# Split products of a decoder step with both the moving operand and the output addressed from the last column to the first

## The chip, the cores and the metric

The kernel runs as one program on 1 core of one Trainium2 chip. The time is the device time of one execution in microseconds (us). Three executions of the kernel before gave 1012.27, 1013.05 and 1013.24 us, median 1013.05 us. The profile shown below is of one further execution of the same kernel.

## What is computed

One inference step of a decoder trunk of two layers for 264 tokens: 256 of a new sequence (the prompt) and 8 single tokens of a decode batch. The model width is 1024, the inner width of the feed-forward part is 2816. All inputs, weights and results are float32.

```python
for li in range(DEPTH):                       # DEPTH = 2
    x = x + 0.5 * swiglu(rmsnorm(x, norm_ffn1[li]), ffn1_w_gate[li], ffn1_w_up[li], ffn1_w_down[li])
    h = rmsnorm(x, norm_mix[li])
    if li % 2 == 0:   # HGRN2 heads || gated DeltaNet heads, one input and one output projection
        y, ... = even_mixer(h, ...)
    else:             # causal pooling over windows 2/4/8/16, a linear map per group
        y, ... = pool_mixer(h, ...)
    x = x + y
    x = x + 0.5 * swiglu(rmsnorm(x, norm_ffn2[li]), ffn2_w_gate[li], ffn2_w_up[li], ffn2_w_down[li])
y = rmsnorm(x, final_norm)

def swiglu(h, wg, wu, wd):
    return (jax.nn.silu(h @ wg) * (h @ wu)) @ wd
```

So there are four feed-forward parts (FFN 0 to 3), an even mixer between FFN 0 and FFN 1, and an odd mixer between FFN 2 and FFN 3. Besides `y` the step returns the recurrent states.

## The kernel before, in words

Everything is held transposed: channels on the 128 partitions, the 264 tokens (`TOK`) along the free dimension. A large product `h @ w` is cut into blocks of 128 x 128 weights; the weights are the stationary operand of TensorE, the 264 token columns are the moving operand, and the result goes to 264 columns of a PSUM bank (`ps[:, d, 0:TOK]`, eight banks of 512 columns).

To keep near float32 accuracy with the fp32r format, each operand is split in a high and a low part: `w_hi` and `w_lo` for the weights, `x_hi`/`x_lo`, `xw_hi`/`xw_lo` or `a_hi`/`a_lo` for the activations. The helper `three` (lines 1782 to 1788) issues the three matmuls of one split product: high weights by high activations (L1786), high weights by low activations (L1787), low weights by high activations (L1788). All three add to the same 264 columns of PSUM, and each has a weight load of its own. Every large product of the program goes through `three`: 7488 matmuls in all.

The weights pass through a ring. SyncE loads a slot of 128 x 1024 float32 from HBM into `raw`, ScalarE rounds it to `w_hi` (L599), VectorE writes the remainder to `w_lo` (L1253), and TensorE uses the slot in 24 matmuls and counts it in the semaphore `used`. There are four slots of `raw` and four of `w_hi`/`w_lo`; the two engines work three slots ahead of TensorE.

An FFN has 44 slots of gate and up weights (`blk`, `blk_slot`, in which the moving operand is `xw_hi`/`xw_lo`) and then 22 slots of down weights. The down part is issued by `down(f, ds)`: row `f` of the 22 rows of activations `a_hi`/`a_lo` is multiplied with slot `f` of the weights for the eight output tiles `ds`, one PSUM bank each. Rows 2 to 17 run in a loop of two turns over eight rows (L1895), with the row picked by a register; the rest is written out. Each row of `a_hi`, `a_lo`, `xw_hi` and `xw_lo` is 320 elements apart from the next (`ROW`, 1280 bytes) with 264 used; the rows of `x_hi` and `x_lo`, which the even mixer's projections use, are 264 elements (1056 bytes) apart.

The order of the work on every engine is written out by hand, and semaphores tie the engines together.

Of the kernel before, what the change touches and what calls it, by code (L numbers as in the profile page):

```python
# [32 lines left out]
P = 128  # L33
EPS = 1e-6
PROMPT, NSAMP = 256, 8
TOK = PROMPT + NSAMP
CH = PROMPT // P
D, DFF = 1024, 2816
KD, KF = D // P, DFF // P
# [36 lines left out]
def build(nc, A, O_):  # L76
# [8 lines left out]
    with ctx:  # L85
        def sb(name, shape, dt=F32, on=None):
            return (on or ctx).enter_context(nc.sbuf_tensor(name, shape, dt))
# [33 lines left out]
        with ExitStack() as ffn_space:  # L121
            padding("a_hi_start", 8, ffn_space)
            a_hi = sb("a_hi", [P, KF, ROW], F32R, ffn_space)[:, :, 0:TOK]
            padding("a_lo_start", 0, ffn_space)
            a_lo = sb("a_lo", [P, KF, ROW], F32R, ffn_space)[:, :, 0:TOK]
# [81 lines left out]
        ps = ctx.enter_context(nc.psum_tensor("ps", [P, 8, 512], F32))  # L207
# [41 lines left out]
        def banks_of(n, b):  # L249

            g = 4 * (b % 2) + (2 if n == 3 else 0)
            return g, (g + 2) % 8
# [9 lines left out]
        def v(base, i, per):  # L262
            return base if i is None else base + i * per
# [1515 lines left out]
        def _(pe):  # L1779
            mm = nc.tensor.matmul  # L1780

            def three(out, s, c0, hi, lo, first, last):

                wh = w_hi[:, s % SPL, c0:c0 + P]
                wl = w_lo[:, s % SPL, c0:c0 + P]
                mm(out, wh, hi, start=first, stop=False)  # L1786
                mm(out, wh, lo, start=False, stop=False)  # L1787
                return mm(out, wl, hi, start=False, stop=last)  # L1788

            def blk_slot(s, half, banks, i=None, k_wait=None, hi=x_hi, lo=x_lo, order=range(KD)):  # L1790

                pe.wait_ge(lo_done, v(s + 1, i, 8))
                for k in order[4 * half:4 * half + 4]:
                    if k_wait:
                        pe.wait_ge(*k_wait(k))
                    for j in range(2):
                        ins = three(ps[:, banks + j, 0:TOK], s, k % 4 * BLK + j * P, hi[:, k, :], lo[:, k, :],
                                    k == order[0], k == order[-1])
                ins.then_inc(used, 1)
                return ins  # L1800

            def xw_slot(s, half, banks, n=None, i=None):

                order = ORDER5 if n == 5 else range(KD)
                blk_slot(s, half, banks, i, n is not None and (lambda k: (xwlo_done, 8 * n + order.index(k) + 1)),
                         *parts(n), order)

            def norm(n):

                alone = range(POOLED[n], KD)  # L1810
                for z in alone:
                    pe.wait_ge(sq_done, 8 * n + z + 1)
                    mm(ps[:, sum_bank(n), 0:TOK], mean_w[:, :], hn[:, tile_of(n, z), :], start=z == alone[0], stop=False)
                pe.wait_ge(pooled, n + 1)
                mm(ps[:, sum_bank(n), 0:TOK], mean_w[:, :], hn[:, tile_of(n, 0), :], start=not alone, stop=True)\
                    .then_inc(ss_done, 1)

            def first_slots(s, banks, n):
                pe.wait_ge(x_done, 8 * (n - 1) + banks + 2)
                xw_slot(s, 0, banks, n)  # L1820
                xw_slot(s + 1, 1, banks, n)
                norm(n)

            def opening(banks):

                def by_quarters(s, half, bank):
                    for k in range(4 * half, 4 * half + 4):
                        pe.wait_ge(*((lo_done, s + 1) if k % 4 == 3 else (st("lo_part"), 3 * s + k % 4 + 1)))
                        pe.wait_ge(xwlo_done, k + 1)
                        for j in range(2):  # L1830
                            ins = three(ps[:, bank + j, 0:TOK], s, k % 4 * BLK + j * P, xw_hi[:, k, :], xw_lo[:, k, :],
                                        k == 0, k == 7)
                    ins.then_inc(used, 1)

                by_quarters(0, 0, banks)
                by_quarters(1, 0, banks + 2)
                by_quarters(2, 1, banks)
                xw_slot(3, 1, banks + 2)
                norm(0)

            def ffn(n):
                s0, b0, nn = S_FFN[n], NB * n, FFN_NORM[n]

                def blk(b, i=None):
                    s = s0 + 4 * (b - b0)
                    banks, up_banks = banks_of(n, b - b0)
                    if n == 3 and b == b0:
                        pe.wait_ge(prod_done, b)
                        pe.wait_ge(x_done, 8 * 4 + 2)
                        xw_slot(s, 0, banks, 5)  # L1850
                        pe.wait_ge(x_done, 8 * 4 + 4)
                        xw_slot(s + 1, 0, up_banks, 5)
                        xw_slot(s + 2, 1, banks, 5)
                        norm(5)
                        xw_slot(s + 3, 1, up_banks, 5)
                        return
                    if b == b0:
                        first_slots(s, banks, nn)
                    else:
                        xw_slot(s, 0, banks, None, i)  # L1860
                        xw_slot(s + 1, 1, banks, None, i)
                    if b:
                        pe.wait_ge(prod_done, v(b, i, 2))
                    if b == b0:
                        pe.wait_ge(x_done, 8 * nn)
                    xw_slot(s + 2, 0, up_banks, None, i)
                    xw_slot(s + 3, 1, up_banks, None, i)

                if n:
                    blk(b0)  # L1870
                else:
                    opening(0)
                with pe.Fori(0, NB // 2) as i:
                    blk(b0 + 1, i)
                    blk(b0 + 2, i)
                s1 = s0 + 4 * NB

                def down(f, ds, i=None):

                    hi, lo = (a_hi[:, f, :], a_lo[:, f, :]) if i is None else \  # L1880
                        [a[:, bass.ds(i * 8 + f, 1), :].rearrange("p a t -> p (a t)") for a in (a_hi, a_lo)]
                    for d in ds:
                        ins = three(ps[:, d, 0:TOK], s1 + f, d * P, hi, lo, f == 0, f == KF - 1)
                    return ins

                pe.wait_ge(lo_done, s1 + 2)
                pe.wait_ge(alo_done, b0 + NB - 1)
                free, last = ((6, 7, 0, 1), range(2, 6)) if n == 3 else (range(4, 8), range(4))
                down(0, free)  # L1890
                down(1, free)
                pe.wait_ge(prod_done, b0 + NB)
                down(0, last).then_inc(used, 1)
                down(1, last).then_inc(used, 1)
                with pe.Fori(0, 2) as i:  # L1895
                    for f in range(2, 10):
                        pe.wait_ge(lo_done, v(s1 + f + 1, i, 8))
                        down(f, range(8), i).then_inc(used, 1)
                for f in range(18, KF - 2):
                    pe.wait_ge(lo_done, s1 + f + 1)  # L1900
                    down(f, range(8)).then_inc(used, 1)

                pe.wait_ge(lo_done, s1 + KF)
                pe.wait_ge(alo_done, b0 + NB)
                for d in range(KD):
                    ins = down(KF - 2, [d])
                    if d == KD - 1:
                        ins.then_inc(used, 1)
                    down(KF - 1, [d]).then_inc(res_done if d < KD - 1 else used, 1)
# [3 lines left out]
            for _ in range(WARM):  # L1913
                mm(ps[:, 0, 0:P], mean_w[:, :], mean_w[:, :], start=True, stop=True)
            ffn(0)
            even_tensor(pe, mm, three, blk_slot, first_slots, xw_slot)
            ffn(1)
            ffn(2)
            odd_tensor(pe, mm, three, first_slots, xw_slot)
            ffn(3)  # L1920
# [26 lines left out]
            for z in (6, 0, 7):  # L1947
                ins = mm(ps[:, 6, 0:NSAMP], mean_w[:, :], hn[:, z, PROMPT:TOK], start=z == 6, stop=z == 7)
# [221 lines left out]
```

## Time and profile before

| | |
|---|---|
| median of three executions | 1013.05 us |
| the profiled execution's own time | 1012.74 us |
| its span, first to last instruction | 1011.0 us |
| granted TensorE clock | 0.999 of full |
| PE busy | 1002.0 us (99%) |
| PEld (weight loads) busy | 990.2 us (98%) |
| VectorE busy | 665.2 us (66%) |
| ScalarE busy | 510.1 us (50%) |
| DMA | 176 GB/s mean |

```text
span 1011.0 us, 21425 instructions
## 1 busy us (share of the span) xinstructions
PE 1002.0 (99%) x8382; PEld 990.2 (98%) x8382; DVE 665.2 (66%) x896; ACT 510.1 (50%) x716; POOL 97.9 (10%) x158
## 2 busy tenths in 40 slices
PE   9999999999999999999999999999999999999998
PEld 8999999999999989999999999999999999999998
DVE  6766564588887877766664495666546986666543
ACT  7544443476784646444443474444436364444334
POOL 6800000010021202000000020000001020000001
PEclk9999999999999999999999999999999999999999
DMA  7665566555453525655556556556654536556551
GB/s 255 198 204 185 183 211 206 194 169 169 145 166 115 164 80 167 207 168 183 191 177 196 179 173 211 188 170 209 190 179 144 168 126 210 167 187 191 184 186 44
DMA packets 49749, 177.90 MB, mean 176 GB/s; under 512 B 5944, under 2 KB 5960, under 8 KB 49680
## 3 DMA queue, kind: packets, MB, share of 16 engines
q1 hardware_dynamic: 46224, 165.50, 50.9%
q0 software_dynamic: 3184, 11.35, 3.7%
q8 instruction: 36, 0.59, 0.2%
q10 hardware_dynamic: 288, 0.32, 0.1%
q14 instruction: 17, 0.14, 0.0%
HBM read 171.19 MB, written 6.52 MB: 176 GB/s over the span
## 4 chain that ended last, share of the span: by engine, by line
PE 92%; DVE 4%; ACT 2%; issue 1%; DMA 1%; POOL 0%; SPq 0%; DVEq 0%; ACTq 0%; POOLq 0%
PE ps L1786 29%; PE ps L1787 28%; PE ps L1788 28%; PE ps L1612 1%; DVE w_lo L1253 1%; DMA raw<-in_ffn_w_gate 1%; DVE PT L1212 1%; PE ps L1622 0%; PE ps L1585 0%; ACT xw_hi L609 0%; PE ps L1652 0%; PE ps L1591 0%; POOL hn L1977 0%; ACT w_hi L599 0%; DVE xw_lo L1274 0%
## 5 line engine op out<-in xcount | busy, mean ns | idle before, releaser
L599 ACT CAST w_hi<-raw 128x1024 fp32r<-128x1024 f32 x309 | 322.5, 1049 | 413.8 <-PE ps L1788 411.8
L1253 DVE TENSOR_TENSOR w_lo<-raw,w_hi 128x1024 fp32r<-128x1024 f32 x309 | 374.8, 1229 | 183.4 <-ACT w_hi L599 182.5
L1786 PE MATMUL ps<-xw_hi,w_hi 128*128 128x264 f32 x1472 | 417.7, 284 | 1.7 <-DVE w_lo L1253 1.4
L1787 PE MATMUL ps<-xw_lo,w_hi 128*128 128x264 f32 x1472 | 416.0, 283 | 0.0
L1788 PE MATMUL ps<-xw_hi,w_lo 128*128 128x264 f32 x1472 | 416.0, 283 | 0.0
L1786 PEld LDWEIGHTS ps<-xw_hi,w_hi 128*128 128x128 f32 x1472 | 276.6, 188 | 3.8 <-DVE w_lo L1253 2.2
L1787 PEld LDWEIGHTS ps<-xw_lo,w_hi 128*128 128x128 f32 x1472 | 276.7, 188 | 0.1
L1788 PEld LDWEIGHTS ps<-xw_hi,w_lo 128*128 128x128 f32 x1472 | 276.7, 188 | 0.0
L1786 PE MATMUL ps<-a_hi,w_hi 128*128 (+1 forms) x704 | 198.9, 283 | 0.0
L1787 PE MATMUL ps<-a_lo,w_hi 128*128 (+1 forms) x704 | 198.9, 283 | 0.0
L1788 PE MATMUL ps<-a_hi,w_lo 128*128 (+1 forms) x704 | 198.9, 283 | 0.0
L1787 PEld LDWEIGHTS ps<-a_lo,w_hi 128*128 128x128 f32 x704 | 132.3, 188 | 0.0
L1788 PEld LDWEIGHTS ps<-a_hi,w_lo 128*128 128x128 f32 x704 | 132.3, 188 | 0.0
L1786 PEld LDWEIGHTS ps<-a_hi,w_hi 128*128 128x128 f32 x704 | 132.3, 188 | 0.0
L1304 DVE TENSOR_TENSOR pr<-sg,ps 128x528 f32<-128x528 f32 x44 | 31.0, 704 | 113.0 <-PE ps L1788 112.8
L1786 PE MATMUL ps<-x_hi,w_hi 128*128 128x264 f32 x320 | 92.9, 290 | 0.6 <-DVE x_lo L1137 0.6
L1787 PE MATMUL ps<-x_lo,w_hi 128*128 128x264 f32 x320 | 91.3, 285 | 0.0
L1788 PE MATMUL ps<-x_hi,w_lo 128*128 128x264 f32 x320 | 91.1, 285 | 0.0
L1977 POOL TENSOR_TENSOR hn<-hn 128x264 f32<-128x264 f32 x44 | 38.4, 872 | 541.9 <-ACT hn L604 539.4
L1786 PEld LDWEIGHTS ps<-x_hi,w_hi 128*128 128x128 f32 x320 | 60.4, 189 | 2.9 <-issue 1.8
L1787 PEld LDWEIGHTS ps<-x_lo,w_hi 128*128 128x128 f32 x320 | 60.2, 188 | 0.0
L1788 PEld LDWEIGHTS ps<-x_hi,w_lo 128*128 128x128 f32 x320 | 60.2, 188 | 0.0
(365 smaller groups left out, 755.8 us busy)
## 6 DMA issues: line engine op xcount, KB each, us to landing
raw<-in_ffn_w_up SPq DMA_DIRECT2D x88, 512.0 KB, 4.2
raw<-in_ffn_w_down SPq DMA_DIRECT2D x88, 512.0 KB, 4.2
raw<-in_ffn_w_gate SPq DMA_DIRECT2D x87, 512.0 KB, 4.3
raw<-in_w_in_even SPq DMA_DIRECT2D x32, 512.0 KB, 3.3
raw<-in_w_out_even SPq DMA_DIRECT2D x8, 512.0 KB, 3.7
raw<-in_pool_w_in SPq DMA_DIRECT2D x8, 512.0 KB, 3.8
out<-SBUFS POOLq DMA_DIRECT2D x4, 512.0 KB, 3.5
x<-in_x SPq DMA_DIRECT2D x4, 264.0 KB, 5.2
```

The lines of the kernel that those rows point to most:

```text
L599: nc.scalar.copy(w_hi[:, w % SPL, :], raw[:, w % RAW, :]).then_inc(hi_done, 1)
L1212: link(V.tensor_tensor(dst[:, pair, lo:end], src[:, pair, lo:end], src[:, pair, lo - back:end - back], ALU.add))
L1253: nc.vector.tensor_tensor(w_lo[:, w % SPL, :], raw[:, w % RAW, :], w_hi[:, w % SPL, :].bitcast(F32), ALU.subtract).then_inc(lo_done, 1)
L1304: nc.vector.tensor_tensor(pr[:, :, :], sg[:, :, :], ps[:, st4:st4 + 2, 0:TOK], ALU.mult)\
L1612: ins = mm(psC[:, i, :], KS[:, i * P:(i + 1) * P], (QG if r else QP)[:, i * P:(i + 1) * P], start=True, stop=True)
L1786: mm(out, wh, hi, start=first, stop=False)
L1787: mm(out, wh, lo, start=False, stop=False)
L1788: return mm(out, wl, hi, start=False, stop=last)
L1977: ins = G.tensor_tensor(acc, acc, hn[:, tile_of(n, z), :], ALU.add)
```

## The change

Two edits. In `three`, the output and the two moving operands are turned around before the three matmuls: column 263 is read first and written first, column 0 last. Since input and output are turned alike, each result stays at its place. It holds for all 7488 matmuls of the helper. In the down part of an FFN, the loop of two turns is written out: `down` loses its register index, and rows 2 to 19 are issued one after the other.

```diff
@@ -1783,6 +1783,7 @@
 
                 wh = w_hi[:, s % SPL, c0:c0 + P]
                 wl = w_lo[:, s % SPL, c0:c0 + P]
+                out, hi, lo = out[:, ::-1], hi[:, ::-1], lo[:, ::-1]
                 mm(out, wh, hi, start=first, stop=False)
                 mm(out, wh, lo, start=False, stop=False)
                 return mm(out, wl, hi, start=False, stop=last)
@@ -1875,12 +1876,10 @@
-                def down(f, ds, i=None):
-
-                    hi, lo = (a_hi[:, f, :], a_lo[:, f, :]) if i is None else \
-                        [a[:, bass.ds(i * 8 + f, 1), :].rearrange("p a t -> p (a t)") for a in (a_hi, a_lo)]
+                def down(f, ds):
+
                     for d in ds:
-                        ins = three(ps[:, d, 0:TOK], s1 + f, d * P, hi, lo, f == 0, f == KF - 1)
+                        ins = three(ps[:, d, 0:TOK], s1 + f, d * P, a_hi[:, f, :], a_lo[:, f, :], f == 0, f == KF - 1)
                     return ins
@@ -1892,11 +1891,7 @@
                 down(1, last).then_inc(used, 1)
-                with pe.Fori(0, 2) as i:
-                    for f in range(2, 10):
-                        pe.wait_ge(lo_done, v(s1 + f + 1, i, 8))
-                        down(f, range(8), i).then_inc(used, 1)
-                for f in range(18, KF - 2):
+                for f in range(2, KF - 2):
                     pe.wait_ge(lo_done, s1 + f + 1)
                     down(f, range(8)).then_inc(used, 1)
```

TensorE's program at the entry of the down loop of FFN 0 before (a row is line, operation, output and inputs; `a_hi` and `a_lo` are the split activations):

```order
L1788 MATMUL ps<-a_hi,w_lo 128x264
L1895 UNCONDITIONAL_BRANCH
L1895 ISA
L1786 ISA
L1786 MATMUL ps<-a_hi,w_hi 128x264
L1787 REGISTER_ALU
L1787 MATMUL ps<-a_lo,w_hi 128x264
L1788 MATMUL ps<-a_hi,w_lo 128x264
```

The same place now, where every line number is one higher:

```order
350 L1787 MATMUL ps<-a_hi,w_hi 128x264
351 L1788 MATMUL ps<-a_lo,w_hi 128x264
352 L1789 MATMUL ps<-a_hi,w_lo 128x264
353 L1787 MATMUL ps<-a_hi,w_hi 128x264
354 L1788 MATMUL ps<-a_lo,w_hi 128x264
355 L1789 MATMUL ps<-a_hi,w_lo 128x264
```

The branch, the loop's set-up and the instructions that work out the row's address are gone; the matmuls stand as they stood.

The end of that loop before:

```order
L1788 MATMUL ps<-a_hi,w_lo 128x264
L1895 REGISTER_ALU
L1895 COMPARE_AND_BRANCH
L1786 MATMUL ps<-a_hi,w_hi 128x264
L1787 MATMUL ps<-a_lo,w_hi 128x264
```

The counter and the branch go too. TensorE's program grows from 3926 to 4586 rows since each loop body stands twice; the matmuls executed stay the same, in the same order. The programs of VectorE and ScalarE are the same as before.

## Rows read from the trace of the kernel before

**Rows 1.** The page: busy time, share of the span, instructions.
```profile
PE 1002.0 (99%) x8382; PEld 990.2 (98%) x8382; DVE 665.2 (66%) x896; ACT 510.1 (50%) x716; POOL 97.9 (10%) x158
```

**Rows 2.** The page's chain that ended last: share of the span by engine.
```profile
PE 92%; DVE 4%; ACT 2%; issue 1%; DMA 1%; POOL 0%; SPq 0%; DVEq 0%; ACTq 0%; POOLq 0%
```

**Rows 3.** The page's groups: line, engine, shapes, count | busy, mean ns | idle before.
```profile
L1786 PE MATMUL ps<-xw_hi,w_hi 128*128 128x264 f32 x1472 | 417.7, 284 | 1.7 <-DVE w_lo L1253 1.4
L1786 PE MATMUL ps<-a_hi,w_hi 128*128 (+1 forms) x704 | 198.9, 283 | 0.0
L1786 PE MATMUL ps<-x_hi,w_hi 128*128 128x264 f32 x320 | 92.9, 290 | 0.6 <-DVE x_lo L1137 0.6
```

**Rows 4.** FFN 0 to 3, busy (x instructions): PE, PEld, DVE, ACT, POOL; PEclk, DMA, GB/s.
```profile
40.00:200.00 160.00, 160.00 (x1321) 160.00 (x1320) 92.66 (x137) 69.00 (x78) 12.98 (x33) 1.00 0.61 196
420.00:580.00 160.00, 160.00 (x1335) 160.00 (x1334) 91.51 (x94) 67.98 (x74) 0.00 (x0) 1.00 0.58 184
600.00:760.00 160.00, 160.00 (x1321) 160.00 (x1320) 94.07 (x98) 68.49 (x75) 2.08 (x3) 1.00 0.62 195
840.00:1000.00 160.00, 160.00 (x1336) 160.00 (x1335) 90.34 (x94) 68.67 (x78) 0.12 (x1) 1.00 0.53 170
```

**Rows 5.** PE in order of time around a wait of FFN 0: start, us.
```profile
7.25 0.28 PE L1788 MATMUL ps<-xw_hi,w_lo 128*128 128x264 f32 x1
7.37 0.29 PE L1786 MATMUL ps<-xw_hi,w_hi 128*128 128x264 f32 x1
7.50 0.28 PE L1787 MATMUL ps<-xw_lo,w_hi 128*128 128x264 f32 x1
7.62 0.28 PE L1788 MATMUL ps<-xw_hi,w_lo 128*128 128x264 f32 x1
8.09 0.39 PE L1786 MATMUL ps<-xw_hi,w_hi 128*128 128x264 f32 x1 [0.19 <-DVE w_lo L1383]
```

**Rows 6.** Groups of PE from 7.62 to 7.7 us: the last three before that wait.
```profile
L1786 PE MATMUL ps<-xw_hi,w_hi 128*128 128x264 f32 x1 | 0.3, 288 | 0.0
L1787 PE MATMUL ps<-xw_lo,w_hi 128*128 128x264 f32 x1 | 0.3, 285 | 0.0
L1788 PE MATMUL ps<-xw_hi,w_lo 128*128 128x264 f32 x1 | 0.3, 278 | 0.0
```

**Rows 7.** Groups of PE, input projection, rows 0 to 3 of `x_hi`, 234.3 to 236.8 us.
```profile
L1787 PE MATMUL ps<-x_lo,w_hi 128*128 128x264 f32 x8 | 2.3, 283 | 0.0
L1786 PE MATMUL ps<-x_hi,w_hi 128*128 128x264 f32 x8 | 2.3, 283 | 0.0
```

**Rows 8.** The same, rows 4 to 7 of `x_hi`, 237.3 to 239.8 us.
```profile
L1787 PE MATMUL ps<-x_lo,w_hi 128*128 128x264 f32 x8 | 2.3, 287 | 0.0
L1786 PE MATMUL ps<-x_hi,w_hi 128*128 128x264 f32 x7 | 2.0, 286 | 0.0
```

**Rows 9.** Lines 1712 (forward) and 1717 (`DEC[:, 4 + h, ::-1]`): ns min/median/max.
```profile
L1712 PE MATMUL ps<-DEC,VN x8: 275/275/275, 362.9 to 363.7; 128*128 128x128 f32 x8
L1717 PE MATMUL ps<-DEC,VN x8: 275/275/275, 364.0 to 366.2; 128*128 128x128 f32 x8
```

**Rows 10.** Line 1774, float32 matmuls of 264 columns: ns min/median/max.
```profile
L1774 PE MATMUL ps<-hn,AT x16: 386/386/387, 803.5 to 806.9; 128*128 128x264 f32 x16
```

**Rows 11.** Busy time by stretch, FFN 0's down part: across the loop's turn, then behind the loop.
```profile
165.00:175.00 10.00, 10.00 (x85) 10.00 (x84) 4.66 (x4) 3.46 (x4) 0.88 (x1) 1.00 0.59 196
191.00:201.00 10.00, 10.00 (x84) 10.00 (x84) 5.89 (x10) 6.12 (x11) 0.38 (x1) 1.00 0.60 203
```

**Rows 12.** Groups from 430 to 560 us (FFN 1): the weight ring's two engines.
```profile
L1253 DVE TENSOR_TENSOR w_lo<-raw,w_hi 128x1024 fp32r<-128x1024 f32 x46 | 55.5, 1223 | 27.6 <-ACT w_hi L599 27.6
L599 ACT CAST w_hi<-raw 128x1024 fp32r<-128x1024 f32 x46 | 48.3, 1051 | 75.0 <-PE ps L1788 75.0
```

**Rows 13.** Instruction fetch, the page's DMA queues: packets, MB, share.
```profile
q8 instruction: 36, 0.59, 0.2%
q14 instruction: 17, 0.14, 0.0%
```

## The prediction

> **What bounds the kernel now.** Start with the page's busy shares: TensorE is busy 99% of the span, the next engine, VectorE, 66% [rows 1]. The chain of waits says the same: 92% of it is TensorE's own work [rows 2]. The groups then show whose work it is: the three lines of `three` hold nearly all of TensorE's time, with an idle time before them of 1.7 and 0.6 us in two of the largest groups [rows 3]. Their counts are 1472, 704 and 320 for each of the three lines, so 3 x 2496 = 7488 matmuls.
>
> The mean lengths in [rows 3] are not what a matmul costs, since records overlap. The stretches give the cost: 1321 matmuls in 160 us of FFN 0 and of FFN 2, that is 121.1 ns each, and 1335 and 1336 in the same time of FFN 1 and FFN 3, 119.8 ns each [rows 4]. So 1 ns on each of the 7488 matmuls is 7.5 us of the kernel, and the smallest change that a measurement of this kernel can tell from none, 0.2% or 2.0 us, is 0.27 ns on each. That is the scale on which the reversal must be judged.
>
> [...] Two readings show a part that varies. First, beside a wait at 7.6 us: four matmuls start 0.12 to 0.13 us apart, the last of them at 7.62, and the next only at 8.09 [rows 5]. The one at 7.62 has no weight load running beside it (the next load waits too), and its record is 278 ns long, while the two before it, each with a load alongside, have 285 and 288 [rows 6]; the mean over the program is 283 [rows 3]. One record isn't a law, and 278 also occurs at times in the running stream; I read it as a floor, of which the mean stands 5 ns above. Second, in the input projection of the even mixer, where the rows of `x_hi` are 1056 bytes apart and so start at varying offsets, rows 0 to 3 give 283 ns and rows 4 to 7 give 286 and 287 [rows 7, 8], with the same instruction, weights and output otherwise. So where the moving read stands relative to something else, most likely the weight load's read, costs a matmul between 0 and about 9 ns.
>
> **The reversal.** It adds no instruction. It turns the moving read and the PSUM write of all 7488 matmuls; the weight loads stay. What I can say from rows on its direct price: line 1717 reads its moving operand backwards already, writes forwards, and has 275 ns, the same as line 1712, which reads forwards [rows 9]. So a backward read as such is free in a float32 matmul. But float32 goes through the array at half the pace: 264 columns have 386 ns at line 1774 [rows 10] against 283 for fp32r, 103 ns more for the same columns. At full pace no backward read stands in the trace, and a backward PSUM write stands nowhere. The bounds on the sum are therefore:
>
> - below: every record falls to 278 ns, -5 ns x 7488 = -37 us;
> - above, if the reversal only moves the read to another offset: the worst of [rows 8], +4 ns x 7488 = +30 us;
> - above, if backward at full pace falls back to the pace of float32: +103 ns x 7488 = +771 us.
>
> Which value do I take? Forwards the excess was at least 283 - 278 ns on average at the offsets of [rows 3, 7], and higher in [rows 8]; a mere shift of offset would thus hardly gain, and only another direction relative to the weight load's read can go below. I take half of the excess away, -2.5 ns x 7488 = -18.7 us. It is an estimate in the middle of 0 and the floor, not a reading: the row that it is nearest to is the 283 of [rows 3], and the sign is the real bet.
>
> [...]
>
> **The loop written out.** TensorE loses, per FFN, a counter, a branch and the row's register arithmetic. Across the turn of the loop 85 matmuls lie in 10 us; behind the loop, in straight code, 84 [rows 11]. So the loop costs nothing now (its instructions run ahead of the array while matmuls are queued) and removing it gains nothing: 0 us. It adds 660 rows of program, fetched once. All instruction fetch is 0.73 MB and 0.2% of the DMA engines' time [rows 13]; even doubled it would stay below 1% beside a DMA share of 0.53 to 0.62 [rows 4]. I take 0. If that cover failed it would be a pause of TensorE in the down parts, of the size of a DMA's landing and visible at once.
>
> **What is late next.** If TensorE gets faster, its feeders must follow. A slot is 24 matmuls, 2.9 us; at 118.5 ns it is 2.84 us. VectorE spends 1.22 and ScalarE 1.05 us per slot [rows 12] and both are three slots ahead; in the FFNs VectorE is busy 90 to 94 of 160 us and the DMA share is at most 0.62 [rows 4]. Nothing comes near. So a gain in pace is kept whole.
>
> **The sum.** 1012.74 us (the profiled execution, span 1011.0 and 1.7 around it) - 18.7 + 0 = 994.0. That execution is 0.3 us below the median of the runs, so 994 us.
>
> **The rivals.**
>
> Offset only (slower). The moving read now starts at byte 1052 of its row and not at 0, and the PSUM write at column 263; if all that matters is the offset to the weight load's read, an aligned start that was at the good end (283 in [rows 3, 7]) is given up for an unknown one. Taking the middle of [rows 7, 8], 285 ns, that is +2 ns x 7488 = +15 us, 1028 us; the range of it is 1013 to 1043. For it: one stage shows that the same matmul differs by offset. Against it: that stage changes only the start, not the direction. It decides as soon as the pace in the FFNs is above 121.3 ns.
>
> Direction does not matter (no change). The two reads are symmetric, or the reversal is undone on the way to the hardware. 1013 us. For it: [rows 9]. Against: FFN 0 and FFN 1 run the same instructions at 121.1 and 119.8 ns [rows 4], so even a small disturbance moves the pace by 1.3 ns, which over the two slower FFNs (2 x 1584 matmuls) is 4 us either way. Exactly no change is thus not very likely.
>
> Half pace (much slower). The full pace needs an ascending step at one of the two ends. +771 us, 1784 us. For it only that no row shows the operation; against it [rows 9].
>
> **How the numbers follow.** Faster by the direction: 0.47, with 994 as its middle and 975 to 1010 as its own range. Offset only: 0.30. No change: 0.18, most of it within 0.2% and the rest split by the 4 us above. Half pace: 0.05. With that split: faster 0.48, same 0.15, slower 0.37. The range goes from the floor, 1012.7 - 37 = 975, a little lower for a floor that one record shows, to 1034, which holds most of the offset case: 972 to 1034.
>
> **What would show it.** Right: records of `a_hi`, `xw_hi` and `x_hi` at about 280 ns, 1345 or more matmuls in 160 us of each FFN, and the difference between the stretches of rows 0 to 3 and 4 to 7 of `x_hi` changed. Wrong in sign: 285 ns and fewer than 1321. Half pace: records near 386. No effect: 283 and the same two counts, 1321 and 1335. For the loop: no gap of TensorE in the down parts and no shape missing in their rows. If time is gained and the records stay at 283 ns, then my mechanism is wrong even if the number is right.

## The result and the profile after

The changed kernel takes 1007.09 us (median of 4 runs, 1006.67 to 1007.45) against 1013.04 us (4 runs, 1012.27 to 1013.24): ratio 0.9947 on record, interval 0.9931 to 0.9963 (the two medians alone would give 0.9941). It is faster by 6 us; the forecast was 994 us, a gain of 19. The time lies inside the range of 972 to 1034.

Its profiled execution took 1007.26 us, span 1005.5 against 1011.0. First the page of the changed kernel: the busy shares, the first line of `three` with each operand (now L1787), and instruction fetch.

```profile
PE 996.3 (99%) x8382; PEld 984.7 (98%) x8382; DVE 664.9 (66%) x896; ACT 509.6 (51%) x716; POOL 97.9 (10%) x158
...
L1787 PE MATMUL ps<-xw_hi,w_hi 128*128 128x264 f32 x1472 | 418.4, 284 | 1.9 <-DVE w_lo L1253 1.5
L1787 PE MATMUL ps<-a_hi,w_hi 128*128 128x264 f32 x704 | 199.2, 283 | 0.0
L1787 PE MATMUL ps<-x_hi,w_hi 128*128 128x264 f32 x320 | 92.6, 289 | 0.6 <-DVE x_lo L1137 0.6
...
q8 instruction: 42, 0.69, 0.3%
q14 instruction: 17, 0.14, 0.0%
```

TensorE's busy time fell by 5.7 us, though the mean records of these groups hardly moved: 284, 283 and 289 ns, where they were 284, 283 and 290 [rows 3]. The length of a record can't be where the time came from. `a_hi` has one form where the loop made two, and fetch grew from 0.73 to 0.83 MB [rows 13].

Next the stretches of [rows 4], in the same columns, of the changed kernel.

```profile
40.00:200.00 160.00, 160.00 (x1335) 160.00 (x1335) 94.43 (x142) 70.91 (x82) 13.94 (x35) 1.00 0.62 199
420.00:580.00 160.00, 160.00 (x1336) 160.00 (x1335) 91.60 (x97) 69.94 (x78) 0.00 (x0) 1.00 0.57 184
600.00:760.00 160.00, 160.00 (x1336) 160.00 (x1334) 92.78 (x96) 69.37 (x76) 2.09 (x3) 1.00 0.59 196
840.00:1000.00 160.00, 160.00 (x1335) 159.73 (x1334) 88.18 (x95) 70.85 (x88) 3.75 (x5) 1.00 0.49 161
```

FFN 1 and FFN 3 had 1335 and 1336 matmuls before and have them still. FFN 0 and FFN 2 went from 1321 to 1335 and 1336. The change made the slow FFNs equal to the fast ones, and nothing faster than those.

A count needs care: a record is 283 ns long, so some two records that began before a stretch reach into it. The mean distance from start to start is therefore 160 us / (1335.5 - 2) = 120.0 ns, and 160 / (1321 - 2) = 121.3 ns. I call this distance the pace. Below it is worked out from the starts of the records, with pauses left out: over whole FFNs it is 121.3, 120.0, 121.3 and 120.1 ns in FFN 0 to 3 before (FFN 3 has 121.4 ns for 8 us up to a wait at 829.3 us, and 120.0 behind it), 120.0 in all four after.

The order of time shows how. TensorE in FFN 0, first before, then after; columns are start and length in us.

```profile
99.81 0.29 PE L1788 MATMUL ps<-xw_hi,w_lo 128*128 128x264 f32 x1
99.94 0.28 PE L1786 MATMUL ps<-xw_hi,w_hi 128*128 128x264 f32 x1
100.06 0.28 PE L1787 MATMUL ps<-xw_lo,w_hi 128*128 128x264 f32 x1
100.17 0.28 PE L1788 MATMUL ps<-xw_hi,w_lo 128*128 128x264 f32 x1
100.30 0.28 PE L1786 MATMUL ps<-xw_hi,w_hi 128*128 128x264 f32 x1
100.42 0.29 PE L1787 MATMUL ps<-xw_lo,w_hi 128*128 128x264 f32 x1
```

```profile
99.82 0.28 PE L1789 MATMUL ps<-xw_hi,w_lo 128*128 128x264 f32 x1
99.94 0.28 PE L1787 MATMUL ps<-xw_hi,w_hi 128*128 128x264 f32 x1
100.06 0.28 PE L1788 MATMUL ps<-xw_lo,w_hi 128*128 128x264 f32 x1
100.18 0.28 PE L1789 MATMUL ps<-xw_hi,w_lo 128*128 128x264 f32 x1
100.30 0.28 PE L1787 MATMUL ps<-xw_hi,w_hi 128*128 128x264 f32 x1
100.42 0.28 PE L1788 MATMUL ps<-xw_lo,w_hi 128*128 128x264 f32 x1
```

Before, the starts stand 0.13, 0.12, 0.11, 0.13 and 0.12 us apart; in full they are 116, 120, 121, 126 and 124 ns in turn, and five make 606.7 ns, the 121.3 of FFN 0. After, every start is 120 ns behind the last. The groups say the same of the lengths: from 100.06 to 100.07 us of before three records that overlap, then a stretch of 0.9 us after.

```profile
L1788 PE MATMUL ps<-xw_hi,w_lo 128*128 128x264 f32 x1 | 0.3, 288 | 0.0
L1786 PE MATMUL ps<-xw_hi,w_hi 128*128 128x264 f32 x1 | 0.3, 285 | 0.0
L1787 PE MATMUL ps<-xw_lo,w_hi 128*128 128x264 f32 x1 | 0.3, 278 | 0.0
```

```profile
L1787 PE MATMUL ps<-xw_hi,w_hi 128*128 128x264 f32 x3 | 0.8, 283 | 0.0
```

So the 278 ns that I took for a floor in [rows 6] belongs to a rhythm in which a short record alternates with longer ones. Its mean is 283, like that of the changed kernel's steady stream, at a slower pace.

The even mixer's input projection gained as well. A stretch of 23.2 us of it, before and after:

```profile
228.30:251.50 23.20, 23.20 (x192) 23.20 (x191) 20.66 (x39) 15.26 (x23) 1.79 (x2) 1.00 0.55 172
```

```profile
226.10:249.30 23.20, 23.20 (x194) 23.16 (x192) 20.83 (x39) 15.48 (x23) 1.79 (x2) 1.00 0.54 174
```

192 matmuls became 194; over the 960 matmuls on `x_hi` and `x_lo` the pace went from 122.3 to 120.9 ns. Rows 4 to 7, whose records had 286 and 287 ns [rows 8], have 284 and 283.

The sum is thus: FFN 0 and FFN 2, 2 x 1584 x 1.33 ns = 4.2 us, and the projections, 960 x 1.4 ns = 1.4 us. That makes 5.6 us; the span fell by 5.5.

### The profile page after: what moved, and what is told of

It is laid out like the page before. It is cut to its first block, busy times and chain, and to the rows that moved or that the text cites. A ratio compares the mean times of both kernels' runs of the same rounds, so it can differ in the third digit from the quotient of the medians.

```text
span 1005.5 us, 21213 instructions
## 1 busy us (share of the span) xinstructions
PE 996.3 (99%) x8382; PEld 984.7 (98%) x8382; DVE 664.9 (66%) x896; ACT 509.6 (51%) x716; POOL 97.9 (10%) x158
## 4 chain that ended last, share of the span: by engine, by line
PE 91%; DVE 4%; ACT 2%; issue 1%; DMA 1%; POOL 0%; SPq 0%; ACTq 0%; DVEq 0%; POOLq 0%
PE ps L1787 28%; PE ps L1789 28%; PE ps L1788 28%; DVE w_lo L1253 1%; PE ps L1612 1%; DMA raw<-in_ffn_w_gate 1%; DVE PT L1212 1%; PE ps L1622 0%; PE ps L1585 0%; ACT xw_hi L609 0%; PE ps L1652 0%; DVE rstd L1280 0%; PE ps L1591 0%; POOL hn L1972 0%; ACT w_hi L599 0%
## 5 line engine op out<-in xcount | busy, mean ns | idle before, releaser
L1787 PE MATMUL ps<-xw_hi,w_hi 128*128 128x264 f32 x1472 | 418.4, 284 | 1.9 <-DVE w_lo L1253 1.5
L1787 PEld LDWEIGHTS ps<-xw_hi,w_hi 128*128 128x128 f32 x1472 | 276.7, 188 | 3.8 <-DVE w_lo L1253 2.4
L1787 PE MATMUL ps<-a_hi,w_hi 128*128 128x264 f32 x704 | 199.2, 283 | 0.0
L1788 PE MATMUL ps<-a_lo,w_hi 128*128 128x264 f32 x704 | 199.2, 283 | 0.0
L1789 PE MATMUL ps<-a_hi,w_lo 128*128 128x264 f32 x704 | 199.2, 283 | 0.0
L1787 PEld LDWEIGHTS ps<-a_hi,w_hi 128*128 128x128 f32 x704 | 132.4, 188 | 0.0
L1304 DVE TENSOR_TENSOR pr<-sg,ps 128x528 f32<-128x528 f32 x44 | 31.0, 705 | 111.8 <-PE ps L1789 111.7
L1787 PE MATMUL ps<-x_hi,w_hi 128*128 128x264 f32 x320 | 92.6, 289 | 0.6 <-DVE x_lo L1137 0.6
L1787 PEld LDWEIGHTS ps<-x_hi,w_hi 128*128 128x128 f32 x320 | 60.2, 188 | 2.9 <-issue 2.3
```

Of the source, the lines that this page charges most:

```text
L1304: nc.vector.tensor_tensor(pr[:, :, :], sg[:, :, :], ps[:, st4:st4 + 2, 0:TOK], ALU.mult)\
```

## The experiments

Theories at the start: that the direction of the moving read sets the pace, or that of the PSUM write, or that the loop does. Times are medians over all executions; where five or three rounds were timed the ratio to the kernel before has its interval. Windows are read in the columns of [rows 4], over 90 us of FFN 0, 1, 2 or 3 (from 40, 420, 600 and 840 us). There 752 or 753 matmuls are a pace of 120.0 ns and 744 or 745 one of 121.3. Every number of a single stage comes from the one profiled execution of its kernel.

**The loop written out alone** (`three` as before, diff as in the change's second edit).

> The down loop written out, nothing reversed. Read-direction theory: the gain is the reversal's, so this has the paces of before, 121.3 ns per matmul in FFN 0 and 2 and 120.0 in FFN 1 and 3, and 1013 us. Rival, straight code is what steadies TensorE: 120.0 ns in all down parts, and since a rhythm once entered lasts, perhaps in the next FFN too; 1007 to 1010 us.

Measured: 1011.8 us (12 executions), ratio 0.9997, 0.9982 to 1.0013. The loop is worth nothing, as forecast. But its trace isn't that of the kernel before:

```profile
40.00:130.00 90.00, 90.00 (x744) 90.00 (x743) 56.68 (x62) 40.84 (x48) 9.92 (x30) 1.00 0.57 183
420.00:510.00 90.00, 90.00 (x752) 90.00 (x752) 57.40 (x63) 40.65 (x46) 0.00 (x0) 1.00 0.58 186
600.00:690.00 90.00, 90.00 (x744) 90.00 (x743) 57.50 (x63) 40.63 (x46) 2.09 (x3) 1.00 0.61 201
840.00:930.00 90.00, 90.00 (x745) 90.00 (x743) 56.46 (x62) 40.51 (x47) 0.00 (x0) 1.00 0.57 185
```

FFN 3 is at 121.3 here, where it stood at 120.0 before. This was the first hint that the pace of FFN 3 is not fixed by its code. The 34 executions of the kernel before in this and the next three comparisons say that paces are drawn anew each time. They aren't spread evenly but stand in clusters some 2.1 us apart, which is 1584 x 1.33 ns, one FFN at the other pace:

| executions | time, us | FFNs at 121.3 ns, read from the spacing |
|---|---|---|
| 3 | 1008.5 to 1008.8 | 0 |
| 15 | 1009.9 to 1011.5 | 1 |
| 10 | 1012.6 to 1013.5 | 2 |
| 6 | 1014.4 to 1015.4 | 3 |

The profiled executions fit: two slow FFNs and 1012.74 us before, three and 1014.75 us here, one and 1011.45 us with only the write turned (below), three and 1015.1 us with the forward kick (further down). The other executions left no trace, so for them the last column is an inference, and no trace shows the row with none.

The draw is not the same for every FFN. In these four traces FFN 1 is at 120.0 each time and FFN 2 at 121.3 each time; FFN 0 and FFN 3 differ from trace to trace. No cluster with four slow FFNs stands in the table either.

**All turned but the loop's rows** (rows 2 to 17 of the down parts stay in a loop, forward).

```diff
-                out, hi, lo = out[:, ::-1], hi[:, ::-1], lo[:, ::-1]
+                if turned:
+                    out, hi, lo = out[:, ::-1], hi[:, ::-1], lo[:, ::-1]
```

```profile
145.00:189.00 44.00, 44.00 (x369) 44.00 (x369) 20.84 (x58) 16.00 (x16) 1.78 (x2) 1.00 0.65 213
718.00:762.00 44.00, 44.00 (x365) 44.00 (x364) 18.38 (x15) 15.73 (x15) 0.00 (x0) 1.00 0.57 189
```

The same forward loop ran at 120.0 ns in one and at 121.3 in the other (and in FFN 1 and 3), in one execution, while all turned parts ran at 120.0. From this start the forward stream has two paces; the turned stream, from its own start, shows one.

**Only the moving read turned, and only the write turned.**

```diff
-                out, hi, lo = out[:, ::-1], hi[:, ::-1], lo[:, ::-1]
+                hi, lo = hi[:, ::-1], lo[:, ::-1]
```

```diff
-                out, hi, lo = out[:, ::-1], hi[:, ::-1], lo[:, ::-1]
+                out = out[:, ::-1]
```

> Loop written out and only the two moving operands reversed; the outputs are written forward, so that the tokens of each product come out in reverse order (left out: the right order of the tokens). If the gain comes from the moving read against the weight load's read, 120.0 ns in all FFNs and 1007 us. If it comes from the PSUM write, the paces of before (121.3, 120.0, 121.3, 120.0) and 1013 us.

> Loop written out and only the PSUM write reversed, the moving read forward (left out: the right order of the tokens). Mirror of the run with the moving operands alone: moving-read theory 1013 us with 121.3 ns in FFN 0 and 2; PSUM-write theory 1007 us with 120.0 ns everywhere.

Measured: the read alone 1007.59 us (11 executions), ratio 0.9962, 0.9948 to 0.9977; the write alone 1012.58 us (12 executions), ratio 1.0006, 0.999 to 1.0023. FFN 0 and FFN 2 of the first, then of the second:

```profile
40.00:130.00 90.00, 90.00 (x753) 90.00 (x752) 57.06 (x62) 41.35 (x48) 9.53 (x30) 1.00 0.60 187
600.00:690.00 90.00, 90.00 (x752) 90.00 (x752) 57.12 (x62) 41.87 (x48) 2.09 (x3) 1.00 0.65 199
```

```profile
40.00:130.00 90.00, 90.00 (x753) 90.00 (x752) 57.01 (x62) 42.06 (x48) 10.06 (x31) 1.00 0.59 187
600.00:690.00 90.00, 90.00 (x744) 90.00 (x744) 56.68 (x63) 40.33 (x47) 2.08 (x3) 1.00 0.62 201
```

With the read turned everything is as in the changed kernel, the projections at 120.9 ns too. With the write turned the two paces are there as before, and the projections at 122.25. The whole effect is the moving read's, and the direction of the write costs nothing that can be measured. Turning the read changes two things at once, though: the direction, and the byte at which the read begins (1052 of its row in place of 0). The two shifts of the start further down take that up.

**A kick ahead of each FFN.** Is a pace picked by how the stream is entered? One more float32 matmul stands ahead of the block loop, forward and turned.

```diff
+                if n in (0, 1, 2, 3):
+                    mm(ps[:, banks_of(n, 1)[0], 0:128], mean_w[:, :], mean_w[:, 0:128], start=True, stop=True)
```

> The kernel before with one more float32 matmul of 128 columns (two instructions, about 0.22 us) ahead of the block loop of each FFN; its output is overwritten. Rhythm theory: the forward stream can settle in more than one rhythm and the way it is entered picks one, so at least one FFN changes its pace (FFN 0 or 2 to 120.0, or FFN 1 or 3 to 121.3). Rival, the pace belongs to the addresses or to the code of an FFN: 121.3, 120.0, 121.3, 120.0 as before. Time 1009 to 1019 us by the first, 1014 us by the second.

> The same four extra matmuls in the changed kernel. Theory that the reversed stream has only one rhythm: 120.0 ns in all four FFNs whatever the entry, 1008 us. Rival, it was luck that all four entries of the changed kernel hit 120.0: one FFN at 121.3 or another pace.

Measured, one execution each: 1015.1 us forward (1012.61 for the kernel before beside it), 1007.63 turned. FFN 3 forward, then turned:

```profile
840.00:930.00 90.00, 90.00 (x744) 90.00 (x744) 56.13 (x62) 40.57 (x47) 0.00 (x0) 1.00 0.57 186
```

```profile
840.00:930.00 90.00, 90.00 (x752) 90.00 (x752) 57.13 (x62) 41.62 (x48) 0.00 (x0) 1.00 0.57 181
```

This kick did not move the turned kernel from 120.0 in any FFN. Forward, FFN 3 has the slow pace, but since it also has it in an execution without a kick, one run doesn't show that the kick did it. What the kick did in FFN 1 is plainer: ahead of it, at 406 us, the starts stand 115, 123, 122 and 120 ns apart in turn, behind it all 120. Both are a pace of 120.0, so there are three forward rhythms at two paces, and FFN 1 of before keeps the one with 115 to 123 ns throughout.

Stronger is the trace of before itself. FFN 0 opens in the 121.3 rhythm ([rows 5] shows it at 7.25 to 7.62 us), leaves it at the wait from 18.8 to 20.2 us, runs at 120 ns a start and 281 ns a record up to 26.07 us, waits until 27.03 and is at 121.3 from there on. FFN 3 goes the other way: 121.4 from 820.8 us up to the wait at 829.3, 120.0 from 830.3. So a wait can change the rhythm, in either direction; it needn't, since FFN 3 of the loop written out alone passed the same wait and stayed at 121.3. Between two waits of FFN 0, from 22.4 to 24.7 us:

```profile
L1786 PE MATMUL ps<-xw_hi,w_hi 128*128 128x264 f32 x7 | 2.0, 281 | 0.0
```

**Is 120.0 a floor of columns, of loads or of banks?** FFN 0 to 3 of the turned kernel with 264, 256, 240 and 208 columns:

```diff
+                m = width[0]
+                out, hi, lo = out[:, 0:m], hi[:, 0:m], lo[:, 0:m]
```

> The changed kernel with fewer moving columns in three FFNs: 264 in FFN 0, 256 in FFN 1, 240 in FFN 2, 208 in FFN 3 (left out: the last tokens of the products there). [...]

> The kernel before with 264, 256, 240 and 208 moving columns in FFN 0 to 3 (left out: the last tokens of the products there). The reversed kernel gave 120.0, 118.3, 111.7, 111.7. If the two directions differ only where the stream is tighter than the loads, FFN 2 and 3 are 111.7 again, FFN 1 is 118.3 or up to 1.5 ns more, FFN 0 is 120.0 or 121.3. If forward reads cost something of their own, FFN 2 and 3 are slower too.

The same numbers of columns, but with 64 stationary columns in the second and third matmul of FFN 1 to 3:

```diff
+                if width[0] < TOK:
+                    mm(out[0:64], wh[:, 0:64], lo, start=False, stop=False)
+                    n = P if last else 64
+                    return mm(out[0:n], wl[:, 0:n], hi, start=False, stop=last)
```

> The reversed widths (264, 256, 240, 208 in FFN 0 to 3) with weight loads of 64 columns in the second and third matmul of FFN 1 to 3 (left out: the last tokens, and half of the correction products). Three starts then hold one full load and two half ones. [...] 256 columns stay at 118.3 if they are the matmul's own.

Measured, one execution each: 980.8 us turned, 987.02 forward, 969.28 turned with loads of 64. They do less work, so only the paces can be compared. In ns, worked out from the records' starts:

| columns | turned | forward | turned, loads of 64 |
|---|---|---|---|
| 264 | 120.0 | 121.3 | 120.0 (loads of 128) |
| 256 | 118.3 | 120.0 | 119.7 |
| 240 | 111.7 | 112.0 | 111.1 |
| 208 | 111.7 | 111.7 | 101.6 |

FFN 2 and FFN 3 of the turned kernel with full loads, then with loads of 64:

```profile
600.00:690.00 90.00, 90.00 (x808) 90.00 (x807) 60.42 (x67) 45.26 (x51) 2.08 (x3) 1.00 0.64 212
840.00:930.00 90.00, 90.00 (x808) 90.00 (x808) 59.25 (x63) 43.72 (x48) 0.00 (x0) 1.00 0.60 202
```

```profile
600.00:690.00 90.00, 90.00 (x813) 90.00 (x811) 60.69 (x67) 45.25 (x51) 2.08 (x3) 1.00 0.67 218
840.00:930.00 90.00, 90.00 (x888) 90.00 (x887) 62.67 (x67) 47.03 (x52) 0.00 (x0) 1.00 0.68 220
```

At 208 columns the full load of weights set the 111.7 ns, since with shorter loads the count rose from 808 to 888. At 240 it hardly did (808 to 813), and at 264 not at all, as the next pair shows. At 256 the shorter loads made the pace worse, 119.7 in place of 118.3, so the load beside a matmul does more than set a least distance. What sets the pace where the size of the load doesn't, 120.0 ns at 264 columns above all, stays open. (The same edit also narrows the output of those two matmuls to 64 partitions; the two are not told apart.)

The text ahead of the prediction says that a change in a record's length shows how long a matmul's own columns took to go through. It doesn't. With 32 columns fewer, at the same 111.7 ns, the record got no shorter; FFN 2 (240 columns), then FFN 3 (208), turned, full loads:

```profile
L1791 PE MATMUL ps<-xw_hi,w_hi 128*128 128x240 f32 x270 | 74.3, 275 | 0.0
L1791 PE MATMUL ps<-xw_hi,w_hi 128*128 128x208 f32 x214 | 59.1, 276 | 0.0
```

**Smaller loads in all FFNs**: 128, 96, 64 and 32 stationary columns for the second and third matmul in FFN 0 to 3, turned and forward.

```diff
+                m = load[0]
+                mm(out[0:m], wh[:, 0:m], lo, start=False, stop=False)
+                m = P if last else m
+                return mm(out[0:m], wl[:, 0:m], hi, start=False, stop=last)
```

> The changed kernel with smaller weight loads in the second and third matmul of each split product: 128 columns in FFN 0, 96 in FFN 1, 64 in FFN 2, 32 in FFN 3 (left out: those parts of the correction products). [...]

> Forward operands as before, loop written out, and smaller weight loads in the second and third matmul: 128 columns in FFN 0, 96 in FFN 1, 64 in FFN 2, 32 in FFN 3 (left out: those parts of the correction products). If the forward rhythm (records of 278 to 288 ns in turn, 120.0 or 121.3 ns on average) comes from the weight load's read beside the moving read, it changes its length or fades as the loads shrink: records of one length in FFN 3. If it is the matmul's own, FFN 3 still shows 278 to 288 ns in turn.

Measured, one execution each: 1007.62 us turned, with 120.0 in all FFNs, and 1009.41 forward (1014.65 for the kernel before beside it). FFN 3 turned, then forward:

```profile
840.00:930.00 90.00, 90.00 (x752) 84.38 (x751) 57.13 (x63) 41.60 (x48) 0.00 (x0) 1.00 0.55 181
```

```profile
840.00:930.00 90.00, 90.00 (x751) 84.58 (x751) 57.03 (x63) 40.83 (x46) 0.00 (x0) 1.00 0.57 180
```

PEld is busy 84.4 of 90 us, so loads are no longer back to back, and the turned pace hasn't moved: at 264 columns the size of the load isn't what holds it at 120.0. Forward, no FFN showed 121.3; in FFN 1 to 3 the starts still alternated (126, 116 and 118 ns in turn in FFN 1) but averaged 120.1 or 120.2, which no FFN with full loads settled at. So the load beside the matmul shapes the rhythm. That it takes the 121.3 away is likely, not shown: FFN 2 had 121.3 in all four traces with full loads, but this is one execution, and FFN 0, with full loads, was at 120.0 in it by the draw seen above.

**Output banks in turns** (FFN 1 and 3 of the turned kernel issue the three matmuls of two outputs alternately).

```diff
+                for k, (w, m) in enumerate(((w_hi, hi), (w_hi, lo), (w_lo, hi))):
+                    for out, c0 in zip(outs, c0s):
+                        ins = mm(out, w[:, s % SPL, c0:c0 + P], m, start=first and k == 0, stop=last and k == 2)
```

> The changed kernel; in FFN 1 and 3 the six matmuls of two output tiles alternate between the two PSUM banks, where before three in a row add to one bank. [...]

Measured: 1007.35 us, 120.0 in all four (FFN 1: 753 in 90 us). The repeated write to one bank isn't what holds the pace at 120.0 either.

**Only the start moved, forward.** The used columns of `a_hi`, `a_lo`, `xw_hi` and `xw_lo` stand 7 elements higher, so that a forward read starts 28 bytes into its row, where the turned one starts modulo 32 bytes; loop written out, nothing turned.

```diff
-            xw_hi = sb("xw_hi", [P, KD, ROW], F32R, xw_space)[:, :, 0:TOK]
+            xw_hi = sb("xw_hi", [P, KD, ROW], F32R, xw_space)[:, :, 7:7 + TOK]
```

> Loop written out, forward operands, but the 264 used columns of each row of the activations stand 7 elements (28 bytes) higher. The forward read then starts at byte 28 of its row; the reversed read of the changed kernel starts at byte 1052, which is 28 above a multiple of 1024. If the gain was only the place at which the read starts (my rival of an offset), this is as steady as the changed kernel: 120.0 ns in all four FFNs and 1009 us (the even mixer's rows stay as before), within 1 us in all executions. If it was the direction, executions spread over some 1009 to 1016 us as those of the kernel before and at least one shows an FFN at 121.3 ns.

The turned kernel 224 bytes higher, and the changed kernel once more, beside it:

```diff
-            xw_hi = sb("xw_hi", [P, KD, ROW], F32R, xw_space)[:, :, 0:TOK]
+            xw_hi = sb("xw_hi", [P, KD, ROW], F32R, xw_space)[:, :, 56:56 + TOK]
```

> The changed kernel with the used columns 56 elements (224 bytes) higher, so that the reversed read starts at byte 1276 of its row, the last word below a multiple of 256, about where the forward read of the kernel before starts. Offset theory: the unsteady rhythms of before, 1008 to 1015 us. Direction theory: 120.0 ns in all four FFNs and 1007 to 1008 us in all executions. A third way, both matter: steady but at another pace, up to 122 ns as in rows 3 and 4 of the even mixer, 1015 us or more.

> The changed kernel once more, beside the kernel before on the same chip. Rhythm theory: each of the four FFNs of the kernel before is at 120.0 or 121.3 ns by how it is entered, 2.1 us each, so its executions spread over 8 us and its median moves with the draw (1011.3 us in the first comparison of experiments, 1013.0 in the result); this one stays within 1007 to 1008 us. The true ratio is then 0.996 rather than 0.9947.

Measured against the same 23 executions of the kernel before (median 1012.43, 1008.55 to 1015.04 us):

| kernel | us | ratio | executions |
|---|---|---|---|
| forward, start 28 bytes higher | 1008.77 (1008.34 to 1009.24) | 0.9964, 0.995 to 0.9978 | 10 |
| turned, 224 bytes higher | 1007.23 (1006.92 to 1007.58) | 0.9954, 0.9936 to 0.9971 | 8 |
| changed kernel again | 1007.4 (1006.99 to 1008.0) | 0.9958, 0.9947 to 0.9969 | 10 |

FFN 0 and FFN 2 of the first:

```profile
40.00:130.00 90.00, 90.00 (x753) 90.00 (x752) 57.11 (x62) 40.91 (x47) 9.33 (x27) 1.00 0.59 188
600.00:690.00 90.00, 90.00 (x753) 90.00 (x752) 57.79 (x64) 41.21 (x47) 2.08 (x3) 1.00 0.65 202
```

A forward read 28 bytes off runs at 120.0 in all four FFNs (its starts stand 118 and 122 ns apart in turn), and its executions spread over 0.9 us where those of before spread over 6.5. In the FFNs a new start does what turning the read does. This read and the turned one of the changed kernel begin at the same place, 28 bytes above a multiple of 1024, and have the same pace: where the start is alike, the direction makes no difference that these runs show. The turned read 224 bytes higher speaks for the direction: it starts 4 bytes below a multiple of 256, next to where the forward read of before starts, and has 120.0 in all four FFNs. The 1.4 us that it lacks against the changed kernel are the projections, whose rows I had no room to move: they stay at 122.2 ns forward.

**Another start, in both directions** (24 elements, 96 bytes, higher).

> Loop written out, forward operands, the used columns of the activations' rows 24 elements (96 bytes) higher. By the rows of the even mixer, whose start moves by 32 bytes per row: with the rows of `a_hi` at the offset of row 1 there (120.4 ns), a start 96 bytes higher is that of row 4 (125.2 ns). If the pace of an aligned stage follows from the start offset, the down parts are at 125 ns, and the kernel is up to 6336 x 4.5 ns = 28 us slower than before. If the offset is only worth what it shows in short groups of six matmuls, about 121 ns and 1014 us.

> The changed kernel with the same 24 elements. By direction alone 120.0 ns everywhere and 1007.4 us. If direction and offset both count, the down parts are near row 4 of the even mixer in the changed kernel, 122.3 ns, and the kernel some 5 to 15 us slower than the changed one, but 10 us or more ahead of the forward run with the same start.

Measured, one execution each: 1033.66 us forward (1008.97 for the kernel before beside it), 1020.66 turned. FFN 1 and FFN 2 forward, then turned:

```profile
420.00:510.00 90.00, 90.00 (x742) 90.00 (x741) 57.95 (x63) 40.56 (x47) 0.00 (x0) 1.00 0.54 181
600.00:690.00 90.00, 90.00 (x713) 90.00 (x712) 56.06 (x62) 40.83 (x47) 1.52 (x2) 1.00 0.56 188
```

```profile
420.00:510.00 90.00, 90.00 (x739) 90.00 (x738) 57.56 (x63) 40.17 (x47) 0.00 (x0) 1.00 0.53 181
600.00:690.00 90.00, 90.00 (x739) 90.00 (x738) 59.05 (x66) 42.28 (x49) 2.08 (x3) 1.00 0.60 197
```

Here the forward read has two paces again, 121.7 (FFN 0, 1) and 126.7 (FFN 2, 3), and the turned read one, 122.2. The expectations took 125 and 122.3 ns from row 4 of `x_hi`, whose start lies 96 bytes above that of row 1; so the projections' rows foretold the turned pace and one of the two forward ones. The start alone is worth more than the whole change (this one costs the turned kernel 13 us).

At each start tried the turned read kept a single pace. It doesn't follow that the direction does this. Take the starting byte within the row modulo 32: all turned reads are at 28 (1052, 1276 and 1148), and so is the one forward read that had a single pace; the forward reads with two paces are at 0 (0 and 96). In the projections, whose rows lie 1056 = 33 x 32 bytes apart, the slower forward reads are at 0 and the turned ones at 28 as well. Direction and start modulo 32 thus fit the number of paces equally well. A turned read that starts at a multiple of 32 bytes, or a forward one 28 bytes above the 96, would decide; neither was run.

## Why the prediction was right or wrong

**The bound** was right: TensorE in `three` at a granted clock of 1.00, 7.5 us for each nanosecond. The pace itself was read 0.2 ns too low, since the counts include records that reach in. What 264 columns take by themselves no run shows; the least pace found for them is 120.0 ns, with loads of 128 down to 32 columns.

**The reversal's size** is the step that failed: "-2.5 ns x 7488 = -18.7 us", half way to a floor of 278 ns. The 278 ns was one beat of a rhythm and no floor; a record overlaps the next two, and its length didn't tell the pace (283 at 120.0 and at 121.3). The rows that held the answer were already among mine: FFN 1 and FFN 3 at 1335 and 1336 matmuls [rows 4]. I used them only to bound a rival, "4 us either way". Read as the best that the stream could do, they give 2 x 1584 x 1.33 ns = 4.2 us for the FFNs. What was gained, 5.6 us, is 0.75 ns on each of the 7488 matmuls and not 2.5: 1.33 in two FFNs, 1.4 in the projections, next to nothing elsewhere. Records stayed at 283 ns while time was gained, which the prediction had named as the sign that its mechanism was wrong.

**The reversal's sign** was right, but by luck more than by its reason. The reason was that "only another direction relative to the weight load's read can go below" and that a mere shift of offset "would thus hardly gain". The forward shift of 28 bytes refutes it: it gains as much in the FFNs (0.9964), and a shift of 96 bytes loses in both directions (1033.66 and 1020.66 us). The turned read happened to start at a good byte. What holds of the mechanism is the part "where the moving read stands relative to something else": only the read counts (ratios 0.9962 and 1.0006 for read and write), and its start counts. That the something else is the load's read is supported by the runs with smaller loads, one execution each, and not shown. The gain of 1.4 us in the projections is of the kind that [rows 7, 8] pointed at: it came with shorter records in rows 4 to 7.

**The loop**: 0 us, right (0.9997, 0.9982 to 1.0013). That the loop's instructions run ahead of the array shows in the trace of before: in FFN 0 the branch back stands from 164.84 to 165.06 us, the second turn's first matmul starts at 166.91, and the starts in between go on 116 to 126 ns apart. More fetch (0.83 MB in place of 0.73) did nothing: no pause of TensorE, and the down part across the old turn of the loop (compare [rows 11], 85) has no gap:

```profile
165.00:175.00 10.00, 10.00 (x86) 10.00 (x85) 3.84 (x4) 3.75 (x4) 0.88 (x1) 1.00 0.57 189
```

**What is late next**: nothing, right. The gain of the FFNs is kept whole in the span.

**The rivals.** Offset only, 1028 us: the changed kernel refutes it at its start, yet the mechanism is real; at 96 bytes it gave 1020.66 turned, inside the 1013 to 1043 of that rival. No change, 1013 us: refuted by the interval, though nearer (6 us off) than the forecast (13 us off). Half pace: refuted, records of 283 and not 386 ns, and 120.0 ns from start to start. What float32 costs shows in the starts too: before, its instructions of 264 columns at line 1774 start 222 or 223 ns apart (one of 31 distances is 241), 1.85 times the 120.0 of fp32r, so "half the pace" is nearly right and 103 ns was a fair price for each matmul. And as in the records of [rows 9], so in the starts: the two instructions of a float32 matmul stand 111 or 112 ns apart at line 1712, read forwards, and at line 1717, read backwards.

**The write and the weight loads.** A write with a step of -1 costs nothing here (ratio 1.0006, 0.999 to 1.0023). The turned pace at 264 columns is 120.0 with loads of 128 or of 32 columns, so there the size of the load doesn't show in the pace. It isn't without effect elsewhere: it did change the rhythm forward (126, 116 and 118 ns in turn in FFN 1 with loads of 96, where the loop written out alone had 122, 120, 116 and 122 with full ones), and the turned pace at 256 columns (118.3 and 119.7).

**How large the gain really is.** The kernel before draws a number of slow FFNs in each execution, so its median moves: 1013.04, 1011.3 and 1012.43 us over 4, 34 and 23 executions. Against the 23 the changed kernel's ratio is 0.9958, a gain of 0.4%, where the first four gave 0.5%.

What stays open: why one start of the read has several rhythms that keep themselves up and another has one, whether the direction has any part in it, and what holds 264 columns at 120.0 ns when the load shrinks to 32 columns. That it is the place of the read against the weight load's read fits all runs, but it is argued; weights read in the opposite order weren't tried.

## What to carry to other kernels

Where records overlap, count starts per stretch and never argue from a record's length; and where the same instructions run at two paces in two stretches of one trace, take the faster as the best that this stream is known to do and price a change of layout or direction by that difference. Look at the spread of the executions before the median: clusters at equal distances, 2.1 us here, say that something is drawn anew each time. When a stream of loads and matmuls shows such a spread, try another start of the moving rows; it is a change of one number, and it can lose as well as gain (forward, 28 bytes gave 0.9964 of the time of before; 96 bytes gave 1033.66 us beside 1008.97). And when a change moves two things, here direction and start, give each a run of its own.

## What the hardware showed that I had not expected

- One program, granted clock 1.00: 264-column matmuls at 120.0 or 121.3 ns for most of an FFN, changing at a wait, and executions that differ by 2.1 us for each FFN.
- The start of the moving rows sets the pace: forward 120.0 or 121.3 (0 bytes), 120.0 (28 bytes), 121.7 or 126.7 (96 bytes); turned 120.0 (1052 and 1276 bytes), 122.2 (1148 bytes).
- 240 and 208 columns take the same 111.7 ns with full weight loads; with loads of 64 columns in two of three matmuls 208 take 101.6. At 256 the shorter loads cost 1.4 ns.
- From 264 to 256 columns the turned pace falls by 1.7 ns, from 256 to 240 by 6.6: a matmul's time isn't a straight line in its columns.
